# A two-layer decoder step on one core: one-hot tiles of the late expert chunks in bf16, three weight parts, and another order of a late chunk on TensorE

## The chip, the cores and the metric

The kernel runs on one core of a Trainium2 chip. The metric is device time in microseconds (us) of one launch. Engines are named as the profile names them: PE is TensorE (PEld its weight loads), DVE is VectorE, ACT is ScalarE, POOL is GpSimd, SP issues most DMAs. Line numbers (L1366) are lines of the kernel before.

## What is computed

One inference step of a decoder trunk with two layers (gated linear attention, then a recurrent block) for 288 tokens: 256 of a prompt and 32 of eight sample sequences. Each layer ends in a PEER mixer, and the change lies in it alone:

```python
q = (xb @ w_q).astype(f32).reshape(tb, PEER_HEADS, 2, PEER_DHALF)
s = jnp.einsum('thpd,hpnd->thpn', q, sub_keys.astype(f32))
s_top, i_top = lax.top_k(s, PEER_TOPK)             # 16 of 128 keys, two halves, 8 heads
...                                                # cand, cidx: all 256 sums and pair numbers
best, pos = lax.top_k(cand, PEER_TOPK)
idx = jnp.take_along_axis(cidx, pos, axis=-1)      # expert = first key * 128 + second key
g = jax.nn.softmax(best, axis=-1)
act = jax.nn.gelu(jnp.einsum('thkd,td->thk', u_tab[idx], xb).astype(f32))
wgt = (g * act).astype(xb.dtype)
return jnp.einsum('thk,thkd->td', wgt, v_tab[idx])
```

There are 16384 experts of 1024 numbers in each of the tables u and v, and every token uses 128 of them (8 heads of 16, called slots here).

## The kernel before

**All experts for the prompt.** For the 256 prompt tokens the kernel gathers nothing. It multiplies the hidden state with the whole u table, in 128 chunks of 128 experts (a chunk is one first key), and later all weights with the whole v table, also in 128 chunks. A product in full precision is made of three matmuls in fp32r: the operands are cut into a high and a low part, and high*high, high*low and low*high are added up in PSUM. ACT makes the high part of a chunk of the table (`high`, L778, raw to w_hi, 128x1024), then DVE (`low`, L1732) or POOL (L577, L606) makes the low part (raw minus w_hi, to w_lo). w_hi and w_lo have two buffers each, raw has a ring of four, which SP fills by DMA. On PE a u chunk is `u_high` (16 matmuls of 256 columns: L1332 and L1333 eight times in turn, both with w_hi as weights) and `u_low` (8 matmuls, L1337, with w_lo), into the PSUM tile pu. When `u_low` ends, `split_used` lets ACT write the w_hi buffer of two chunks on.

**Early and late chunks.** Chunks 0 to 63 (EARLY) of u are only multiplied. POOL makes the low part of the first 48 of them, DVE that of 48 to 63. Meanwhile DVE does the top-16 searches (`route`, three token tiles), ACT the softmax exponentials at given chunks (EXP_AT), and PE turns the slot lists with tokens to columns (`turn_slots`, three transposes for each of two token tiles, at chunks 20 and 39 in the first layer, 20 and 44 in the second). The 64 late chunks also build the routing weights, four tokens in each: for a token, the 128x128 matrix of weights over (first key, second key) is a product over the 128 slots of two one-hot matrices, the first of them times the softmax weight. So in a late chunk

- DVE writes oh_eq (`first_hot`, L1953, 128x512: number of the column equal to the slot's first key) and oh_b (`second_hot`, L1960, the same for the second key). The numbers of the slots lie in PSUM (pm bank 1);
- ACT writes oh_hi = oh_eq times the high part of the weight (`times_high`, L908, one instruction for each of the four tokens), POOL writes oh_lo = oh_eq times its low part (`times_low`, L616; oh_lo lies in unused columns of hid_split, so the profile calls it hid_split);
- PE sums the pairs: for each token oh_b as weights, oh_hi (L1366) and oh_lo (L1367) as moving operands of 128 columns, into pm bank 2 or 3. The last increments `oh_used`, which frees the one buffer of each one-hot tile;
- DVE multiplies the result into the activations of the four tokens (`times_g`, L1966), ACT applies gelu to the chunk's own dot products in PSUM (`gelu_in_place`, L886), and DVE multiplies them into row c of the activations (`product`, L1971).

The order of a late chunk on PE is: u_high, pair sums, u_low. On ACT it is: times_high for the next chunk, high for the chunk after that, gelu_in_place. The low parts of the late chunks alternate: POOL makes the even ones in two halves (L606) around its oh_lo tiles, DVE the odd ones (L1732, called in `u_late`). All orders are written out by hand; semaphores connect the engines. In the first layer some chunks carry an extra piece, `ada_step` (L1224, the modulation of later norms).

**After the late chunks** come the 128 v chunks (12 matmuls of 512 columns each), in which the weights are the moving data of the same two-part scheme.

## Time and profile before

| | |
|---|---|
| Three timed runs | 2133.85, 2136.32 and 2136.97 us; median 2136.32 us |
| Profiled execution | 2135.08 us, of which the span from first to last instruction is 2132.9 us |
| PE busy | 2067.8 us (97% of the span), 14238 matmuls |
| DVE, ACT, POOL busy | 1501.6, 1250.6 and 802.0 us (70%, 59%, 38%) |
| Late chunks, first layer | first pair sum at 494.0 us |
| Late chunks, second layer | last pair sums at about 1758 us |
| Granted TensorE clock, mean | 0.988 |

The span is that of the trace, and the time of an execution has some 2 us around it. Busy PE time is the time in which at least one matmul is in flight, and a matmul's end is modelled, so the distance between the starts of two matmuls says what one costs: a row that reads 0.28 us can stand 0.12 us before the next.

### The profile page before, as it was taken

What the parts mean: (1) busy time and instruction counts of PE and PEld (TensorE: products, weight loads), DVE (VectorE), ACT (ScalarE), POOL (GpSimd) and SP (SyncE); (2) the same over time, 40 slices, a digit from 0 to 9 for tenths busy, and PEclk for the clock granted to TensorE, in tenths of its full rate; (3) what the DMA queues carried; (4) which work ended last, traced back from release to release, by engine and by line L of the source; (5) the groups of instructions that cost most, each with busy time, mean ns of one, the idle gap of its engine ahead of it and who ended that gap; (6) DMA issues with size and microseconds to landing.
All of it is one profiled execution on the core that took longest, in us unless ns stands there. A gap on an engine that the chain in (4) does not pass through costs nothing.

```text
span 2132.9 us, 40134 instructions
## 1 busy us (share of the span) xinstructions
PE 2067.8 (97%) x14238; PEld 1834.4 (86%) x14238; DVE 1501.6 (70%) x2698; ACT 1250.6 (59%) x2232; POOL 802.0 (38%) x569
## 2 busy tenths in 40 slices
PE   6999899999999999999998989999999999999998
PEld 3778899999999987777778879999999997777776
DVE  3436579736777778878778563996588887787785
ACT  3534444545666667767754634545566666676774
POOL 1010047754555522223302400688366652222330
PEclk9999999999999999999999989999999999999999
DMA  9745447775555678888864544456544447888883
GB/s 346 278 159 178 151 143 251 239 267 196 188 191 189 201 237 294 296 303 297 296 209 127 153 142 149 147 183 192 189 143 143 138 146 261 299 299 296 297 301 114
DMA packets 125494, 459.95 MB, mean 216 GB/s; under 512 B 14016, under 2 KB 14544, under 8 KB 124352
## 3 DMA queue, kind: packets, MB, share of 16 engines
q1 hardware_dynamic: 102976, 377.14, 52.9%
q0 software_dynamic: 21504, 79.53, 10.1%
q10 hardware_dynamic: 896, 1.76, 0.2%
q8 instruction: 68, 1.11, 0.2%
q14 instruction: 50, 0.41, 0.1%
HBM read 449.93 MB, written 8.44 MB: 215 GB/s over the span
## 4 chain that ended last, share of the span: by engine, by line
PE 92%; DVE 4%; DMA 2%; ACT 1%; issue 1%; SPq 0%; POOL 0%; DVEq 0%; ACTq 0%
PE pu L1332 12%; PE pu L1337 11%; PE pm L1408 11%; PE pm L1410 11%; PE pm L1409 11%; PE pu L1333 11%; PE pu L1202 4%; PE pu L1203 4%; PE pu L1204 4%; PE pm L1367 3%; PE pm L1366 2%; PE pm L1224 1%; PE pm L1672 1%; DMA arena<-in_ada 1%; DVE w_lo L1732 1%
## 5 line engine op out<-in xcount | busy, mean ns | idle before, releaser
L778 ACT ACTIVATE w_hi<-raw 128x1024 fp32r<-128x1024 f32 x600 | 634.0, 1057 | 445.7 <-PE pm L1410 225.4
L1732 DVE TENSOR_TENSOR w_lo<-raw,w_hi 128x1024 fp32r<-128x1024 f32 x444 | 572.3, 1289 | 388.2 <-ACT w_hi L778 377.3
L1332 PE MATMUL pu<-hid_split,w_hi 128*128 128x256 f32 x2048 | 500.3, 285 | 0.0
L1333 PE MATMUL pu<-hid_split,w_hi 128*128 128x256 f32 x2048 | 492.4, 280 | 0.0
L1408 PE MATMUL pm<-w_hi,hid_split 128*128 128x512 f32 x1024 | 405.0, 396 | 3.1 <-DVE hid_split L1995 3.1
L1332 PEld LDWEIGHTS pu<-hid_split,w_hi 128*128 128x128 f32 x2048 | 386.3, 189 | 24.5 <-issue 24.5
L1410 PE MATMUL pm<-w_lo,hid_split 128*128 128x512 f32 x1024 | 403.7, 394 | 0.0
L1409 PE MATMUL pm<-w_hi,hid_split 128*128 128x512 f32 x1024 | 402.9, 394 | 0.0
L1333 PEld LDWEIGHTS pu<-hid_split,w_hi 128*128 128x128 f32 x2048 | 386.1, 189 | 0.0
L577 POOL TENSOR_TENSOR w_lo<-raw,w_hi 128x1024 fp32r<-128x1024 f32 x96 | 229.9, 2396 | 188.4 <-ACT w_hi L778 188.4
L1337 PE MATMUL pu<-hid_split,w_lo 128*128 128x256 f32 x2048 | 290.5, 284 | 0.1
L908 ACT ACTIVATE oh_hi<-oh_eq,sel_w 128x128 fp32r<-128x128 bf16 x512 | 163.9, 391 | 166.2 <-PE pm L1367 164.9
L1337 PEld LDWEIGHTS pu<-hid_split,w_lo 128*128 128x128 f32 x2048 | 259.6, 189 | 0.3 <-DVE w_lo L1732 0.3
L1202 PE MATMUL pu<-hid_split,w_hi 128*128 128x288 f32 x736 | 231.0, 314 | 25.1 <-DVE hid_split L1782 15.9
L1408 PEld LDWEIGHTS pm<-w_hi,hid_split 128*128 128x128 f32 x1024 | 192.9, 188 | 70.9 <-issue 18.4
L1410 PEld LDWEIGHTS pm<-w_lo,hid_split 128*128 128x128 f32 x1024 | 193.0, 188 | 43.6
L1203 PE MATMUL pu<-hid_split,w_hi 128*128 128x288 f32 x736 | 222.9, 303 | 0.0
L1204 PE MATMUL pu<-hid_split,w_lo 128*128 128x288 f32 x736 | 222.0, 302 | 0.0
L1409 PEld LDWEIGHTS pm<-w_hi,hid_split 128*128 128x128 f32 x1024 | 193.2, 189 | 33.4
L606 POOL TENSOR_TENSOR w_lo<-raw,w_hi 128x512 fp32r<-128x512 f32 x128 | 165.0, 1290 | 134.0 <-ACT w_hi L778 134.0
L592 POOL DMA_INDIRECT arena<-in_v_tab,sel_w x64 | 110.2, 1721 | 219.6 <-DVE arena L2021 174.4
L616 POOL TENSOR_TENSOR hid_split<-oh_eq,sel_w 128x512 fp32r<-128x512 bf16 x128 | 133.2, 1041 | 124.6 <-PE pm L1367 124.3
(276 smaller groups left out, 2931.5 us busy)
## 6 DMA issues: line engine op xcount, KB each, us to landing
raw<-in_u_tab SPq DMA_DIRECT2D x256, 512.0 KB, 3.6
raw<-in_v_tab SPq DMA_DIRECT2D x256, 512.0 KB, 3.5
raw<-in_ada SPq DMA_DIRECT2D x80, 512.0 KB, 3.7
raw<-in_wq SPq DMA_DIRECT2D x32, 512.0 KB, 3.5
raw<-in_gla_in SPq DMA_DIRECT2D x24, 512.0 KB, 4.7
raw<-in_rg_in SPq DMA_DIRECT2D x20, 512.0 KB, 3.5
arena<-in_ada SPq DMA_DIRECT2D x8, 1024.0 KB, 16.7
arena<-in_gla_state POOLq DMA_DIRECT2D x8, 512.0 KB, 14.0
```

Source lines behind the costliest of these rows:

```text
L577: pool.tensor_tensor(w_lo[:, s % 2, :], raw[:, slot, :], w_hi[:, s % 2, :].bitcast(F32), ALU.subtract).then_inc(lo_pool, 1)
L778: act.activation(w_hi[:, s2, :], raw[:, s4, :], ACT.Copy).then_inc(hi_done, 1)
L1202: mm(out, w_hi[:, s2, cols], r_hi, start=(kk == 0), stop=False)
L1203: mm(out, w_hi[:, s2, cols], r_lo, start=False, stop=False)
L1204: return mm(out, w_lo[:, s2, cols], r_hi, start=False, stop=(stop and kk == n_k - 1))
L1332: mm(pu[:, s, 0:SEQ], w_hi[:, s % 2, kk * P:kk * P + P], hid_hi[:, kk, 0:SEQ], start=(kk == 0), stop=False)
L1333: mm(pu[:, s, 0:SEQ], w_hi[:, s % 2, kk * P:kk * P + P], hid_lo[:, kk, 0:SEQ], start=False, stop=False)
L1337: last = mm(pu[:, s, 0:SEQ], w_lo[:, s2, kk * P:kk * P + P], hid_hi[:, kk, 0:SEQ], start=False, stop=(kk == KD - 1))
L1408: mm(out, hid_lo[:, s, tok], w_hi[:, s % 2, cols], start=start, stop=False)
L1409: mm(out, hid_lo[:, 4 + s, tok], w_hi[:, s % 2, cols], start=False, stop=False)
L1410: last = mm(out, hid_lo[:, s, tok], w_lo[:, s % 2, cols], start=False, stop=stop)
L1732: tt_(w_lo[:, s2 if l2 is None else l2, :], raw[:, s4, :], w_hi[:, s2, :].bitcast(F32), ALU.subtract).then_inc(lo_done, 1)
```

## The change

It does six things.

1. All one-hot tiles are bf16: oh_b, and oh_w with three parts in place of oh_hi and oh_lo. The softmax weight is cut in three bf16 parts, which together are exact, so that PE does 12 matmuls of 128 columns for the pair sums of a chunk (3 for each token) in place of 8. ACT writes the first part (now its scale is the full weight, rounded when it is written), DVE the second and third (`times_rest`, two instructions of 128x512). POOL writes none.
2. The slots' key numbers are turned as bf16 and stored twice, side by side (pair_s, in SBUF), and the second and third weight parts are stored twice too (part_p, in PSUM, two bf16 in a word), so that every operand of DVE's one-hot instructions ends in a dimension of two adjacent bf16 numbers. The column numbers (iota_b) and an identity (ident_b) are copied to bf16 once at the start.
3. To make these, `route` gets seven more DVE instructions for each of the first two token tiles, `turn_slots` does five transposes in place of three, and DVE makes eight copies to pair_s after the second turn.
4. All low parts of the late chunks are POOL's (`late_low`, whole, 128x1024), none DVE's.
5. On PE a late chunk is now u_high, u_low, pair sums. On ACT gelu_in_place comes ahead of high.
6. pick_id and pick_w (the sample tokens' lists) move to other memory.

```diff
@@ tiles @@
-        oh_b = sb("oh_b", [P, TOKS, NKEY], F32R)
-        oh_hi = sb("oh_hi", [P, TOKS, NKEY], F32R)
+        oh_b = sb("oh_b", [P, TOKS, NKEY], BF16)
+        oh_w = sb("oh_w", [P, 3, TOKS, NKEY], BF16)
+        iota_b = sb("iota_b", [P, NKEY], BF16)
+        ident_b = sb("ident_b", [P, P], BF16)
...
+        pair_p = pm[:, 0, SEQ:2 * SEQ].bitcast(BF16).rearrange("p (a n) -> p a n", a=2)
+        part_p = pm[:, 1, :].bitcast(BF16).rearrange("p (a n d) -> p a n d", a=2, d=2)
@@ POOL @@
-                def low_part(i, c, slot, part):
...
-                def times_low(i, c):
...
+                def late_low(i, c, slot):
                     pool.wait_ge(hi_done, i * 4 + (m0 + EARLY + c + 1))
+                    pool.tensor_tensor(w_lo[:, c % 2, :], raw[:, slot, :], w_hi[:, c % 2, :].bitcast(F32),
+                                       ALU.subtract).then_inc(lo_pool, 1)
@@ ACT, u_late @@
                     times_high(i, c + 1)
                     act.wait_ge(split_used, i * 4 + (m0 + EARLY + c + 1))
+                    gelu_in_place(c)
...
-                    gelu_in_place(c)
@@ PE, turn_slots @@
-                    for a, at in enumerate((pm[:, 1, 0:SEQ], pm[:, 1, SEQ:2 * SEQ], pm[:, 0, 0:SEQ])):
-                        last = pe.transpose(at[:, tt * P:tt * P + P], slot[:, a, :], ident)
+                    for a in range(2):
+                        pe.transpose(pair_p[:, a, tt * P:tt * P + P], part_b[:, a, :], ident_b[:])
+                        pe.transpose(pm[:, 1, a * SEQ + tt * P:a * SEQ + tt * P + P], part_d[:, a, :], ident)
+                    last = pe.transpose(pm[:, 0, tt * P:tt * P + P], part_f[:, 0, :], ident)
@@ PE, u_late @@
                     u_high(s % 4)
+                    pe.wait_ge(lo_pool, i * 4 + (lay * POOL_ALL + POOL_LOWS + s + 1))
+                    u_low(s % 4, s % 2)
...
-                        mm(out, oh_b[:, t, :], oh_hi[:, t, :], start=True, stop=False)
-                        last = mm(out.rearrange("p (a n) -> p a n", a=4), oh_b[:, t, :], oh_lo[:, t], start=False, stop=True)
+                        for part in range(3):
+                            last = mm(out, oh_b[:, t, :], oh_w[:, part, t, :], start=(part == 0), stop=(part == 2))
                     last.then_inc(oh_used, 1)
-                    if s % 2 == 0:
-                        pe.wait_ge(lo_pool, i * 2 + (lay * POOL_ALL + POOL_LOWS + s // 2 + 1))
-                    else:
-                        pe.wait_ge(lo_done, i * 2 + (l0 + EARLY - POOL_LOWS + s // 2 + 1))
-                    u_low(s % 4, s % 2)
@@ DVE, route (token tiles 0 and 1) @@
+                    dve.tensor_copy(part_b[:, 0:2, :], slot[:, 0:2, :])
+                    link(dve.tensor_copy(part_2[:, :, 0], slot[:, 2, :]))
+                    link(dve.tensor_copy(part_f[:, 0, :], part_2[:, :, 0]))
+                    link(tt_(part_f[:, 1, :], slot[:, 2, :], part_f[:, 0, :], ALU.subtract))
+                    link(dve.tensor_copy(part_2, bc(part_f[:, 1, :], P, SLOTS, 2)))
+                    link(dve.tensor_copy(part_f[:, 2, :], part_2[:, :, 0]))
+                    tt_(part_3, bc(part_f[:, 1, :], P, SLOTS, 2), bc(part_f[:, 2, :], P, SLOTS, 2),
+                        ALU.subtract).then_inc(slot_ready, 1)
@@ DVE, peer @@
-                link(dve.tensor_copy(sel_w[:, 0, 0:SEQ], pm[:, 0, 0:SEQ]))
-                tt_(sel_w[:, 1, 0:SEQ], pm[:, 0, 0:SEQ], sel_w[:, 0, 0:SEQ].bitcast(F32), ALU.subtract).then_inc(sel_ready, 1)
+                dve.tensor_copy(sel_w[:], pm[:, 0, 0:SEQ])
+                for a in range(2):
+                    for c in range(4):
...
+                        last = dve.tensor_copy(
+                            pair_s[:, c * TOKS:c * TOKS + TOKS, a * 32:a * 32 + 32].rearrange("p t (i d) -> p t i d", d=2),
+                            src.unsqueeze(3).to_broadcast([P, TOKS, 16, 2]))
+                link(last)
+                dve.nop().then_inc(sel_ready, 1)
...
-                    tt_(oh_eq[:], numbers, bc(pm[:, 1, bass.ds(i * 16 + c * TOKS, TOKS)], P, TOKS, NKEY),
-                        ALU.is_equal).then_inc(eq_ready, 1)
+                    tt_(by_two(oh_eq[:]), numbers, key_of(i, c, 0), ALU.is_equal).then_inc(eq_ready, 1)
...
+                def times_rest(i, c):
+
+                    dve.wait_ge(eq_ready, i * 4 + (g0 + c + 1))
+                    for part in range(2):
+                        last = tt_(by_two(oh_w[:, part + 1]), by_two(oh_eq[:]), weight_of(i, c, part), ALU.mult)
+                    last.then_inc(oh_lo_ready, 1)
...
                     if final < 2:
                         second_hot(i, c + 1)
-                    if c % 2 == 0:
-                        low(i * 4 + (m0 + EARLY + c + 1), slot, 1)
+                        times_rest(i, c + 1)
```

The order on PE in a late chunk of the first layer, before (L1332 and L1333 are u_high's last two matmuls here, L1337 is u_low):

```order
L1332 MATMUL pu<-hid_split,w_hi 128x256
L1333 MATMUL pu<-hid_split,w_hi 128x256
L1366 MATMUL pm<-oh_hi,oh_b 128x128
L1367 MATMUL pm<-hid_split,oh_b 128x128
L1366 MATMUL pm<-oh_hi,oh_b 128x128
L1367 MATMUL pm<-hid_split,oh_b 128x128
L1366 MATMUL pm<-oh_hi,oh_b 128x128
L1367 MATMUL pm<-hid_split,oh_b 128x128
L1366 MATMUL pm<-oh_hi,oh_b 128x128
L1367 MATMUL pm<-hid_split,oh_b 128x128
L1337 MATMUL pu<-hid_split,w_lo 128x256 x8
```

The same place in the changed kernel, where u_high is L1316 and L1317, u_low L1321 and the pair sums L1353:

```order
L1316 MATMUL pu<-hid_split,w_hi 128x256
L1317 MATMUL pu<-hid_split,w_hi 128x256
L1321 MATMUL pu<-hid_split,w_lo 128x256 x8
L1353 MATMUL pm<-oh_w,oh_b 128x128 x12
L1316 MATMUL pu<-hid_split,w_hi 128x256
```

The low part is now needed ahead of the pair sums, and there are 12 of these.

DVE in the second layer, from the last turn's results to the low parts of chunks 48 to 63, before:

```order
L1940 COPY sel_w<-arena 128x32
L1943 CAST sel_w<-pm 128x256
L1944 TENSOR_TENSOR sel_w<-pm,sel_w 128x256
L1953 TENSOR_TENSOR oh_eq<-const,pm 128x512
L1960 TENSOR_TENSOR oh_b<-const,pm 128x512
L1732 TENSOR_TENSOR w_lo<-raw,w_hi 128x1024 x16
```

The same place after, where `low` is L1713:

```order
L1926 COPY coef<-arena 128x32
L1929 COPY sel_w<-pm 128x256
L1933 COPY pair_s<-pm 128x4x32 x8
L1960 TENSOR_TENSOR oh_eq<-iota_b,pair_s 128x512
L1966 TENSOR_TENSOR oh_b<-iota_b,pair_s 128x512
L1972 TENSOR_TENSOR oh_w<-oh_eq,pm 128x512 x2
L1713 TENSOR_TENSOR w_lo<-raw,w_hi 128x1024 x16
```

Eight copies and two products stand ahead of the first low part, and one subtraction is gone.

## Rows read from the trace of the kernel before

**Rows 1.** The chain of waits of the page, by engine.

```profile
PE 92%; DVE 4%; DMA 2%; ACT 1%; issue 1%; SPq 0%; POOL 0%; DVEq 0%; ACTq 0%
```

**Rows 2.** Busy time by engine (us, instructions), clock, DMA; 100 us of late chunks, second layer.

```profile
1600.00:1700.00 100.00, 100.00 (x863) 100.00 (x862) 82.57 (x123) 66.99 (x162) 62.00 (x54) 1.00 0.45 141
```

**Rows 3.** Timeline (start, length, engine, line): one late chunk on PE, second layer.

```profile
1603.15 0.28 PE L1332 MATMUL pu<-hid_split,w_hi 128*128 128x256 f32 x1
...
1605.04 0.22 PE L1366 MATMUL pm<-oh_hi,oh_b 128*128 128x128 f32 x1
1605.09 0.28 PE L1367 MATMUL pm<-hid_split,oh_b 128*128 128x128 f32 x1
...
1605.77 0.28 PE L1367 MATMUL pm<-hid_split,oh_b 128*128 128x128 f32 x1
1605.88 1.16 PE L1337 MATMUL pu<-hid_split,w_lo 128*128 128x256 f32 x8
1606.87 0.28 PE L1332 MATMUL pu<-hid_split,w_hi 128*128 128x256 f32 x1
```

**Rows 4.** Timeline of PE: an early chunk, second layer, and the start of the next.

```profile
1473.16 0.28 PE L1332 MATMUL pu<-hid_split,w_hi 128*128 128x256 f32 x1
...
1475.97 0.28 PE L1332 MATMUL pu<-hid_split,w_hi 128*128 128x256 f32 x1
```

**Rows 5.** Timeline of PE: three transposes of a turn, and the matmul behind them.

```profile
1464.35 0.49 PE L1327 MATMUL pm<-const,arena 128*128 128x128 f32 x3
1464.60 0.36 PE L1332 MATMUL pu<-hid_split,w_hi 128*128 128x256 f32 x1
```

**Rows 6.** Timeline: what follows the pair sums of Rows 3 on ACT, DVE and POOL.

```profile
1606.18 0.69 DVE L1960 TENSOR_TENSOR oh_b<-const,pm 128x512 fp32r<-128x512 f32 x1 [0.54 <-PE pm L1367]
1606.23 1.28 ACT L908 ACTIVATE oh_hi<-oh_eq,sel_w 128x128 fp32r<-128x128 bf16 x4 [1.22 <-PE pm L1367]
...
1606.79 1.62 DVE L1732 TENSOR_TENSOR w_lo<-raw,w_hi 128x1024 fp32r<-128x1024 f32 x1
1607.42 1.05 ACT L778 ACTIVATE w_hi<-raw 128x1024 fp32r<-128x1024 f32 x1
...
1608.54 1.28 POOL L606 TENSOR_TENSOR w_lo<-raw,w_hi 128x512 fp32r<-128x512 f32 x1 [1.22 <-ACT w_hi L778]
```

**Rows 7.** Timeline of ACT: a gelu in place with w_hi's copy behind it.

```profile
1756.12 0.36 ACT L886 ACTIVATE pu<-pu 128x256 f32<-128x256 f32 x1
1756.42 1.04 ACT L778 ACTIVATE w_hi<-raw 128x1024 fp32r<-128x1024 f32 x1
```

**Rows 8.** Line L577 (ns min/median/max): whole low parts on POOL.

```profile
L577 POOL TENSOR_TENSOR w_lo<-raw,w_hi x96: 2347/2396/2417, 277.7 to 1471.7; 128x1024 fp32r<-128x1024 f32 x96
```

**Rows 9.** Groups by line, with shape: DVE's other work in a late chunk.

```profile
L1966 DVE TENSOR_TENSOR arena<-arena,pm 128x512 f32<-128x512 f32 x72 | 48.7, 677 | 0.0
...
L1971 DVE TENSOR_TENSOR arena<-arena,pu 128x256 f32<-128x256 f32 x72 | 29.8, 414 | 23.3 <-ACT pu L886 23.2
```

**Rows 10.** Timeline: ada_step's matmuls in a late chunk of the first layer.

```profile
648.31 0.62 PE L1224 MATMUL pm<-raw,cond 128*9 128x256 f32 x8
```

**Rows 11.** Timeline of DVE, second layer: from the last softmax to chunk 48.

```profile
1473.51 0.19 DVE L1918 TENSOR_REDUCE arena<-arena 128x2 f32<-128x32 f32 x1 [11.80 <-ACT arena L891]
...
1474.82 0.42 DVE L1943 CAST sel_w<-pm 128x256 fp32r<-128x256 f32 x1
1475.27 0.42 DVE L1944 TENSOR_TENSOR sel_w<-pm,sel_w 128x256 fp32r<-128x256 f32 x1
1475.61 0.68 DVE L1953 TENSOR_TENSOR oh_eq<-const,pm 128x512 bf16<-128x512 f32 x1
...
1476.80 2.35 DVE L1732 TENSOR_TENSOR w_lo<-raw,w_hi 128x1024 fp32r<-128x1024 f32 x2
```

**Rows 12.** Timeline, second layer: DVE's last step for token tile 0, and its turn on PE.

```profile
1387.53 1.56 DVE L1920 TENSOR_TENSOR arena<-arena 128x128 f32<-128x128 f32 x1
...
1396.46 0.49 PE L1327 MATMUL pm<-const,arena 128*128 128x128 f32 x3
```

More of the change, by code:

```diff
@@ L283, in build_step @@
         slot_s = area(27072, 3, PICKS)
-        pick_id, pick_w = sel_w[:, 0, SEQ:T].bitcast(U32), sel_w[:, 1, SEQ:T].bitcast(F32)
+        pick_s = coef[:].rearrange("p k b -> p (k b)")
+        pick_id, pick_w = pick_s[:, 0:PICKS].bitcast(U32), pick_s[:, PICKS:2 * PICKS]
+        pair_s = nc.alloc_sbuf_tensor_at("pair_s", [P, 2 * KD, 2 * T], BF16, offset=hid_at)[:, :, 2 * SEQ:2 * T]
+        part_f = area(27264, 3, SLOTS)
+        part_b = area(27648, 2 * SLOTS // 2, dt=BF16).rearrange("p (a n) -> p a n", a=2)
+        part_d = area(27776, 2, SLOTS)
+        part_2, part_3 = [area(27776 + SLOTS * n, SLOTS, dt=BF16).rearrange("p (n d) -> p n d", d=2) for n in range(2)]
         pick_u, pick_g, pick_wa, sum4 = [ada_row[:, n * PICKS:n * PICKS + PICKS] for n in range(4)]
-        oh_lo = hid_split[:, :, SEQ:T].rearrange("p (t a) n -> p t a n", t=TOKS)
         def v_turned(kk):
@@ L406, in u_freed @@
         def u_freed(eng, lay, c):
-            late = (c - EARLY) // 2 + 1
             if c < POOL_LOWS:
@@ L601, in peer_pool @@
                     pick(n)
-                def low_part(i, c, slot, part):
-                    half = slice(part * (D // 2), part * (D // 2) + D // 2)
+                def late_low(i, c, slot):
                     pool.wait_ge(hi_done, i * 4 + (m0 + EARLY + c + 1))
-                    last = pool.tensor_tensor(w_lo[:, c % 2, half], raw[:, slot, half], w_hi[:, c % 2, half].bitcast(F32),
-                                              ALU.subtract)
-                    if part:
-                        last.then_inc(lo_pool, 1)
@@ L620, in late_two @@
-                def late_two(i, c, slot, final=False):
-                    times_low(i, c + 1)
-                    if not final:
-                        low_part(i, c + 2, slot, 0)
-                        times_low(i, c + 2)
-                        low_part(i, c + 2, slot, 1)
-                times_low(0, 0)
-                for part in range(2):
-                    low_part(0, 0, u_load(lay, EARLY)[0], part)
+                    pool.tensor_tensor(w_lo[:, c % 2, :], raw[:, slot, :], w_hi[:, c % 2, :].bitcast(F32),
+                                       ALU.subtract).then_inc(lo_pool, 1)
@@ L630, in peer_pool @@
                 if lay == 0:
-                    for c in range(0, LATE, 2):
-                        late_two(0, c, u_load(0, EARLY + c + 2)[0] if c + 2 < LATE else 0, c + 2 == LATE)
-                else:
-                    with pool.Fori(0, LATE // 4 - 1) as i:
-                        for c in (0, 2):
-                            late_two(i, c, (c + 2) % 4)
-                    late_two(LATE // 4 - 1, 0, 2)
-                    late_two(LATE // 4 - 1, 2, 0, True)
+                    for c in range(LATE):
+                        late_low(0, c, u_load(0, EARLY + c)[0])
+                else:
+                    with pool.Fori(0, LATE // 4) as i:
+                        for c in range(4):
+                            late_low(i, c, c)
@@ L907, in times_high @@
                     for t in range(TOKS):
-                        last = act.activation(oh_hi[:, t, :], oh_eq[:, t, :], ACT.Copy,
-                                              scale=sel_w[:, 0, bass.ds(i * 16 + (c * TOKS + t), 1)].bitcast(F32))
+                        last = act.activation(oh_w[:, 0, t, :], oh_eq[:, t, :], ACT.Copy,
+                                              scale=sel_w[:, bass.ds(i * 16 + (c * TOKS + t), 1)])
                     last.then_inc(oh_hi_ready, 1)
@@ L1942, in peer, with key_of, weight_of, by_two @@
                 dve.wait_ge(slot_t, lay * 2 + 2)
[L1943 to L1946 removed]
+                dve.tensor_copy(sel_w[:], pm[:, 0, 0:SEQ])
+                for a in range(2):
+                    for c in range(4):
+                        src = pair_p[:, a, :].rearrange("p (i c t) -> p c t i", c=4, t=TOKS)[:, c]
+                        last = dve.tensor_copy(
[3 more added lines that the diff above has]
+                dve.nop().then_inc(sel_ready, 1)
+                numbers = iota_b[:].rearrange("p (x d) -> p x d", d=2).unsqueeze(1).to_broadcast([P, TOKS, NKEY // 2, 2])
+                def key_of(i, c, a):
+                    at = pair_s[:, c % 4 * TOKS:c % 4 * TOKS + TOKS, bass.ds(i * 2 + (a * 32 + c // 4 * 2), 2)]
+                    return at.unsqueeze(2).to_broadcast([P, TOKS, NKEY // 2, 2])
+                def weight_of(i, c, part):
+                    return part_p[:, part, bass.ds(i * 16 + c * TOKS, TOKS), :].unsqueeze(2).to_broadcast(
+                        [P, TOKS, NKEY // 2, 2])
+                def by_two(tile):
+                    return tile.rearrange("p t (x d) -> p t x d", d=2)
                 def first_hot(i, c):
```

47 lines of the change are left out of this document (19 added, 28 removed).

## The prediction

> **What bounds the kernel now.** I read the chain of waits first: 92% of it is PE work [rows 1]. Then the busy time by stretch: in 100 us of late chunks PE is busy for all 100 us at a granted clock of 1.00, so its upper level of 2.4 GHz, while DVE has 82.57 us, ACT 66.99 and POOL 62.00 [rows 2]. So a late chunk costs what PE needs for it, and the timeline gives the parts: from 1603.15 to 1606.87 it is 3.72 us, namely 1.89 for the 16 matmuls of u_high (to 1605.04), 0.84 for the 8 pair sums (to 1605.88), 0.99 for the 8 of u_low [rows 3]. An early chunk, the same without pair sums, takes 2.81 us [rows 4]. The pair sums thus cost 3.72 - 2.81 = 0.91 us. Within them starts are (1605.77 - 1605.09) / 6 = 0.113 us apart, but the second starts 0.05 us after the first, whose predecessor had 256 columns [rows 3]. So 128 columns stream in some 0.055 us, and the rest of 0.113 is the wait for the next 128 columns of weights.
>
> **PE's share of the change.** A late chunk becomes 2.81 + 12x, x being the distance of two bf16 pair sums. From below x is 0.055, the streaming. From above it is 0.113, if a column of bf16 weights loads no faster than one of four bytes. Between them stands a row: three transposes, also 128 columns of weights each, pass in 1464.60 - 1464.35 = 0.25 us, 0.083 each [rows 5], so 0.113 is no constant of the load. I take 0.056, because the load is what is late today, and a bf16 column has half the bytes (half of 0.113 is 0.056). A chunk is then 2.81 + 0.67 = 3.48 us, 0.24 less than now. With 0.083 it is 3.81, with 0.113 it is 4.17. The change pays on PE only while x is below 0.91 / 12 = 0.076.
>
> The Trainium skill (TensorE: Matmul & The Clock Gate, section Weight-path perf modes) says that 128 columns of weights of a type other than FP32 are loaded by a fast path, about twice as fast as measured there; this agrees with my choice, and no run here shows it yet. The same page, section Back-to-back issue gap, gives 81 ns for each matmul of 128 columns in a sustained stream of loads and matmuls; by that a chunk would be 2.81 + 0.97 = 3.78 us and the kernel slower, and this is the first rival below.
>
> **What else stands on the loop.** The new order asks for the low part earlier. Let S be the start of the last pair sum of chunk c (1605.77 in [rows 3]). ACT starts its one-hot products at 1606.23, S + 0.46, and is at the w_hi copy 1.19 later (1607.42) [rows 6]; the gelu that now comes first takes 0.30 [rows 7]; POOL starts its low part 1.12 after the copy's start (1608.54) [rows 6] and needs 2.40 for a whole one [rows 8]; 0.07 for the signal to PE, as from the copy's end to POOL (1608.47 to 1608.54). Sum: S + 5.54 for u_low(c+2). PE would want it at S + x + 2.81 (chunk c+1 without pair sums) + 12x + 1.87 (u_high, 2/3 of 2.81) = S + 5.41. So with x at 0.056 PE is 0.13 late: the loop over two chunks is 5.54 + 0.94 (u_low) + 11x = 7.10 us, 3.55 a chunk, rather than 3.48. Today POOL has only half of these low parts, and DVE's are not in two halves; the loop gets its slack from the pair sums that stand ahead of u_low. Now that cover is gone.
>
> In the first layer half of the late chunks carry an ada_step of at least 0.62 us on PE [rows 10]. Two chunks with one such step are 6.96 + 0.62 = 7.58 on PE, above 7.10, so the loop is hidden there. By the table of the ada chunks in the code they leave runs of five chunks in each 16 without one; so 20 of its 64 chunks go at 3.55 and 44 gain the full 0.24.
>
> DVE. Today's one-hot instruction costs (1476.80 - 1475.61) / 2 = 0.60 us, an instruction of half its elements 0.34 (1475.61 - 1475.27) [rows 11]. If pairs of bf16 are taken at two a cycle, DVE's list for a chunk is 4 x 0.34 + 0.60 + 0.42 (durations 677 and 414 ns [rows 9], the first overlapped as 0.60) + 0.2 of waits = 2.6 us; at one a cycle throughout 4 x 0.60 + 1.2 = 3.6 us. DVE starts it at S + 0.41 (1606.18 [rows 6]), so the last third of the weights is ready by S + 1.1 to 2.3, and the pair sums want it at S + 2.9. Two instructions in each chunk now read both operands from SBUF while POOL works: DVE's low part took 1.62 us beside POOL's tile [rows 6], and 2.35 / 2 = 1.18 without [rows 11]. That is 0.44 us for 1.04 us of common time, so I add 0.1 to 0.3 for the two. I expect 2.8 us, below 3.55, and no cost; the highest, 3.9 us, is a rival. The Trainium skill (VectorE: DVE Perf Modes, The perf-mode tier table) has tensor_tensor at one element a cycle when an operand is in PSUM, and times_rest has its weights there. By that rule DVE needs 2.8 + 2 x 0.26 = 3.3 us, still under the loop, so only the sum at chunk 48 below would change, by 0.5.
>
> ACT's list is 1.19 + 0.30 + 0.95 = 2.4 us, as now. POOL's is 2.40 in place of 1.04 + 1.28: it fits. The loads by SP are released by POOL's low part alone; the raw slot is wanted four chunks on, over 10 us later, and I take nothing for it (a landing that is late in the ada runs could take 0 to 4 us in all).
>
> **Work outside the loop.**
> - Seven more instructions in route for each of two token tiles, some 2 us each, up to 5 where the tensor_tensor beside POOL is held up as L1920 is (1.56 us [rows 12]). DVE idles 11.80 us ahead of the last softmax in the second layer [rows 11], and tile 0 is done 1396.46 - 1389.09 = 7.4 us before PE turns it [rows 12]. Hidden; in the first layer, where ada_step makes the chunks longer, too.
> - Second layer, chunk 48. DVE's low part starts at 1476.80, 1.98 us after the first copy to sel_w (1474.82), and ends at about 1477.98; PE, which began the chunk at 1475.97 [rows 4], wants it 1.87 later, at 1477.84. There is no slack. After the change the stretch is 0.34 for the copy, 8 x 0.2 for the copies to pair_s (128 elements; 0.34 is the price of 256), 0.2 of link and nop, 4 x 0.34 for the one-hots and the rests = 3.5. So 1.5 us are added, all of it on the path (bounds 1.0 and 3.0). The low parts that follow take 1.2 us against 2.81 of PE, so DVE is at once ahead again. In the first layer the same work has DVE idle behind it.
> - Turns: 4 x 2 transposes more at 0.083 to 0.11 [rows 5] = 0.7 to 0.9, on PE. Take 0.8.
> - The two bf16 copies at the start stand ahead of DVE's wait for x: nothing. The end of the stage: pair sums come last, DVE has made the v low part by then, and the activations' product follows. It costs up to 0.5 us a layer, or nothing; taken as nothing.
>
> **Sum.** Second layer 64 x (3.72 - 3.55) = 10.9 us gained. First layer 44 x 0.24 + 20 x 0.17 = 14.0. Lost 1.5 + 0.8 = 2.3. Net 22.6 us less. The span goes from 2132.9 to 2110, the profiled execution from 2135.1 to 2112.5. That execution lies 1.2 us under the median of 2136.3, so the time forecast is 2114 us. If the loop doesn't bind, all 128 chunks gain 0.24, net 28 us, 2108. At x = 0.053 and no losses, 2103.
>
> **The rivals.**
> - *The weight load still sets the distance of the pair sums (slower).* Its place is the 12 matmuls of each late chunk, and it decides from x = 0.076 up. For: today the load is what is late, and there are now 12 loads for 8. Against: half the bytes. At 0.083 the time is +128 x 0.09 + 2.3 = +14, 2150; at 0.113 +128 x 0.45 + 2.3 = +60, 2196. Chance 0.18, half of it on each.
> - *The loop through ACT and POOL is longer than I have it (little or no gain).* If POOL is slowed by DVE's bf16 reads, from 2.40 to 2.75, two chunks need 7.45, 3.72 each: no gain in the second layer and in 20 chunks of the first, 10 in the rest, and 2.3 lost: 2128. Against: POOL's low parts range only from 2347 to 2417 ns, whatever DVE did [rows 8]. With a smaller slowing the time lies between 2118 and 2128. Chance 0.14.
> - *DVE doesn't take two elements a cycle, so the bf16 tiles don't do what they are laid out for.* Its list is 3.6 to 3.9 us then. It binds at 3.7 to 3.9 a chunk: from 2136 to 2158. Against: nothing in the trace shows a bf16 pair instruction; the time for 256 elements shows only that cost goes by elements. Chance 0.08.
>
> **How the numbers follow.** The forecast, with loop binding or not, 2103 to 2120, has 0.60. About 0.2% (4.3 us) is what a measurement of this kernel can tell from no change. Faster by more: 0.60 + 0.14 - 0.03 = 0.71. Within it: 0.03 + 0.03 = 0.06. Slower: 0.18 + 0.05 = 0.23. The range 2103 to 2150 leaves out the load at 0.113 and the worst of DVE, some 0.13. The forecast's own range is 2103 to 2120.
>
> **What will show it.** Right: starts of L1353's matmuls 0.055 to 0.06 us apart; chunks of the second layer 3.55 us apart, with PE idle some 0.07 a chunk ahead of L1321 on POOL's w_lo; DVE's one-hots at about 0.4 us in duration; one wait of PE of about 1.6 us ahead of u_low of chunk 48 in the second layer. Wrong: starts 0.08 us apart or more; one-hots still at 0.68; POOL's low parts above 2.45; waits of ACT for u_tab that grow.

## The result and the profile after

The changed kernel takes 2163.8 us (median; 2163.3 to 2165.3), the kernel before 2136.0 us (2133.9 to 2137.0) on the same chip: ratio 1.013, 95% interval 1.012 to 1.015. It is slower by 1.3% where 1% faster was forecast (2114 us), and 14 us above the upper end of the range given, 2150.

PE's busy time and the chain of waits, from the page of the changed kernel:

```profile
PE 2065.5 (95%) x14758; PEld 1813.5 (84%) x14758; DVE 1585.1 (73%) x2934; ACT 1251.1 (58%) x2232; POOL 818.4 (38%) x441
...
PE 67%; DVE 11%; issue 10%; POOL 7%; ACT 2%; DMA 2%; SPq 0%; POOLq 0%; DVEq 0%; ACTq 0%
```

PE was 92% of the chain [rows 1] and is 67%. The busy time of 100 us of late chunks (PE, PEld, DVE, ACT, POOL, granted clock):

```profile
1600.00:1700.00 100.00, 92.17 (x888) 88.03 (x887) 85.27 (x148) 62.81 (x150) 60.21 (x25) 1.00 0.40 126
```

PE, 100.00 there before [rows 2], now stands idle for 8 us at the same granted clock of 1.00. One round of the timeline (start, duration; in brackets the idle time before and its releaser) shows for whom it waits:

```profile
1618.88 0.83 PE L1353 MATMUL pm<-oh_w,oh_b 128*128 128x128 bf16 x12
1618.92 2.37 POOL L609 TENSOR_TENSOR w_lo<-raw,w_hi 128x1024 fp32r<-128x1024 f32 x1 [1.24 <-ACT w_hi L758]
1619.15 2.43 DVE L1960 TENSOR_TENSOR oh_eq<-iota_b,pair_s 128x512 bf16<-128x512 bf16 x1
...
1621.48 1.11 PE L1321 MATMUL pu<-hid_split,w_lo 128*128 128x256 f32 x8
1621.50 0.41 DVE L1983 TENSOR_TENSOR arena<-arena,pu 128x256 f32 x1
1621.71 1.28 ACT L888 ACTIVATE oh_w<-oh_eq,sel_w 128x128 bf16<-128x128 bf16 x4 [2.87 <-DVE oh_eq L1960]
...
1623.15 0.83 PE L1353 MATMUL pm<-oh_w,oh_b 128*128 128x128 bf16 x12 [0.56 <-ACT oh_w L888]
1623.20 1.04 ACT L758 ACTIVATE w_hi<-raw 128x1024 fp32r<-128x1024 f32 x1
...
1624.32 2.50 POOL L609 TENSOR_TENSOR w_lo<-raw,w_hi 128x1024 fp32r<-128x1024 f32 x1 [3.02 <-ACT w_hi L758]
...
1624.37 0.38 PE L1316 MATMUL pu<-hid_split,w_hi 128*128 128x256 f32 x1 [0.39 <-ACT w_hi L758]
```

The first one-hot (L1960) starts 0.23 us behind POOL's low part and takes 2.43 us. It ends at 1621.58, 0.29 after POOL (1621.29). ACT has waited 2.87 us for it, so its products, its next w_hi copy and POOL's next low part come late, and PE waits at L1353 and L1316. All instructions of this line, and of two others (count, min/median/max in ns):

```profile
L1960 DVE TENSOR_TENSOR oh_eq<-iota_b,pair_s x128: 407/414/2462, 422.6 to 1781.4; 128x512 bf16<-128x512 bf16 x128
```

```profile
L1966 DVE TENSOR_TENSOR oh_b<-iota_b,pair_s x128: 405/680/2483, 424.2 to 1784.0; 128x512 bf16<-128x512 bf16 x128
```

```profile
L1972 DVE TENSOR_TENSOR oh_w<-oh_eq,pm x256: 401/407/417, 424.5 to 1784.7; 128x512 bf16<-128x512 bf16 x128
```

All three do 512 bf16 elements. The one with an operand in PSUM always takes 0.41 us, the two with both in SBUF up to 2.48. In the whole trace 127 one-hots start with more than 0.3 us of a POOL instruction still to go, and every one of them ends 0.28 to 0.29 us behind POOL. The same happens in route, in the second layer. DVE's rows, then POOL's:

```profile
1387.58 2.30 DVE L1905 CAST arena<-arena 128x128 f32<-128x128 bf16 x1
...
1390.23 2.46 DVE L1907 CAST arena<-arena 128x256 bf16<-128x256 f32 x1
...
1392.99 2.63 DVE L1909 TENSOR_TENSOR arena<-arena 128x256 bf16<-128x256 f32 x1
```

```profile
1387.34 2.45 POOL L581 TENSOR_TENSOR w_lo<-raw,w_hi 128x1024 fp32r<-128x1024 f32 x1 [0.42 <-ACT w_hi L758]
1390.15 2.40 POOL L581 TENSOR_TENSOR w_lo<-raw,w_hi 128x1024 fp32r<-128x1024 f32 x1 [0.36 <-ACT w_hi L758]
1392.96 2.38 POOL L581 TENSOR_TENSOR w_lo<-raw,w_hi 128x1024 fp32r<-128x1024 f32 x1 [0.41 <-ACT w_hi L758]
```

Each ends 0.09 to 0.28 us behind a POOL instruction. The seven instructions take 8.5 us a tile (1387.09 to 1395.54). With that the 11.80 us of idle time of [rows 11] are gone, DVE makes sel_w at 1476.94 in place of 1474.82, and at chunk 48 PE has (two u_low):

```profile
1481.80 2.08 PE L1321 MATMUL pu<-hid_split,w_lo 128*128 128x256 f32 x8 [4.34 <-DVE w_lo L1713]
...
1487.09 1.53 PE L1321 MATMUL pu<-hid_split,w_lo 128*128 128x256 f32 x8
```

The stall is 4.3 us. Behind it the u_high matmuls start 0.213 us apart in place of 0.117, until about 1488.4: the granted clock is 0.50 there, the lower level of 1.2 GHz, worth 2.9 us (1.0 and 0.4 in these two groups, 16 x 0.096 in between).

**Where the 30.6 us went**, by starts on PE (both executions were profiled once; the last v matmul moved from 2117.3 to 2147.9):

| stretch | before | after | difference |
|---|---|---|---|
| first layer, first to last pair sum | 259.2 | 257.7 | -1.5 |
| second layer, first u_high to first pair sum | 183.1 | 192.6 | +9.5 |
| second layer, first to last pair sum | 235.0 | 255.3 | +20.3 |
| everything else | | | +2.3 |

The 9.5 are 4.3 of stall, 2.9 of clock, 1.4 at the turns (1.1 of it a wait for route's last instruction), and 0.9 because the first pair sum now stands behind a u_low. Of everything else, 2.9 us are lost behind the second layer's last pair sum, and some tenths are won in other places:

```profile
1785.34 0.83 PE L1353 MATMUL pm<-oh_w,oh_b 128*128 128x128 bf16 x12 [0.50 <-DVE oh_w L1972]
1789.36 0.77 PE L1389 MATMUL pm<-w_hi,hid_split 128*128 128x512 f32 x1 [3.19 <-DVE hid_split L2006]
1789.93 0.63 PE L1390 MATMUL pm<-w_hi,hid_split 128*128 128x512 f32 x1
```

PE idles 3.19 us ahead of the first v matmul, where it was 1.53 in the kernel before; a u_low of 0.94 us no longer stands behind the last pair sums. The granted clock is then 0.50 until 1795.2: from the start of the first v matmul to that of the 16th there are 6.23 us where there were 3.55.

### The profile page after: what moved, and what is told of

The parts are those of the page before. It is cut to its first block, busy times and chain, and to the rows that moved or that the text cites. A ratio compares the mean times of both kernels' runs of the same rounds, so it can differ in the third digit from the quotient of the medians.

```text
span 2163.5 us, 41064 instructions
## 1 busy us (share of the span) xinstructions
PE 2065.5 (95%) x14758; PEld 1813.5 (84%) x14758; DVE 1585.1 (73%) x2934; ACT 1251.1 (58%) x2232; POOL 818.4 (38%) x441
## 4 chain that ended last, share of the span: by engine, by line
PE 67%; DVE 11%; issue 10%; POOL 7%; ACT 2%; DMA 2%; SPq 0%; POOLq 0%; DVEq 0%; ACTq 0%
PE pm L1389 11%; PE pm L1391 11%; PE pm L1390 11%; POOL w_lo L609 6%; PE pu L1321 5%; PE pu L1316 5%; PE pu L1317 4%; PE pu L1182 4%; PE pu L1184 4%; PE pu L1183 4%; DVE arena L1819 2%; PE pm L1353 2%; DVE arena L1816 1%; PE pm L1653 1%; PE pm L1204 1%
## 5 line engine op out<-in xcount | busy, mean ns | idle before, releaser
L1713 DVE TENSOR_TENSOR w_lo<-raw,w_hi 128x1024 fp32r<-128x1024 f32 x380 | 467.0, 1229 | 393.6 <-ACT w_hi L758 382.7
L1316 PE MATMUL pu<-hid_split,w_hi 128*128 128x256 f32 x2048 | 509.1, 289 | 6.2 <-ACT w_hi L758 6.2
L1317 PE MATMUL pu<-hid_split,w_hi 128*128 128x256 f32 x2048 | 493.6, 280 | 0.0
L1316 PEld LDWEIGHTS pu<-hid_split,w_hi 128*128 128x128 f32 x2048 | 386.9, 189 | 33.6 <-issue 22.4
L609 POOL TENSOR_TENSOR w_lo<-raw,w_hi 128x1024 fp32r<-128x1024 f32 x128 | 311.5, 2439 | 266.2 <-ACT w_hi L758 266.1
L1317 PEld LDWEIGHTS pu<-hid_split,w_hi 128*128 128x128 f32 x2048 | 387.0, 189 | 0.0
L581 POOL TENSOR_TENSOR w_lo<-raw,w_hi 128x1024 fp32r<-128x1024 f32 x96 | 230.3, 2399 | 189.3 <-ACT w_hi L758 189.3
L1321 PE MATMUL pu<-hid_split,w_lo 128*128 128x256 f32 x2048 | 288.2, 283 | 11.8 <-POOL w_lo L609 7.5
L1321 PEld LDWEIGHTS pu<-hid_split,w_lo 128*128 128x128 f32 x2048 | 261.4, 189 | 18.1 <-POOL w_lo L609 13.4
L888 ACT ACTIVATE oh_w<-oh_eq,sel_w 128x128 bf16<-128x128 bf16 x512 | 163.9, 391 | 192.4 <-DVE oh_eq L1960 98.2
L596 POOL DMA_INDIRECT arena<-in_v_tab,coef x64 | 110.0, 1719 | 219.5 <-DVE arena L2032 174.3
L1182 PEld LDWEIGHTS pu<-hid_split,w_hi 128*128 128x128 f32 x736 | 142.1, 193 | 39.7 <-DVE hid_split L1763 17.3
```

Source lines behind the costliest of these rows:

```text
L609: pool.tensor_tensor(w_lo[:, c % 2, :], raw[:, slot, :], w_hi[:, c % 2, :].bitcast(F32), ALU.subtract).then_inc(lo_pool, 1)
L1182: mm(out, w_hi[:, s2, cols], r_hi, start=(kk == 0), stop=False)
L1316: mm(pu[:, s, 0:SEQ], w_hi[:, s % 2, kk * P:kk * P + P], hid_hi[:, kk, 0:SEQ], start=(kk == 0), stop=False)
L1317: mm(pu[:, s, 0:SEQ], w_hi[:, s % 2, kk * P:kk * P + P], hid_lo[:, kk, 0:SEQ], start=False, stop=False)
L1321: last = mm(pu[:, s, 0:SEQ], w_lo[:, s2, kk * P:kk * P + P], hid_hi[:, kk, 0:SEQ], start=False, stop=(kk == KD - 1))
L1713: tt_(w_lo[:, s2 if l2 is None else l2, :], raw[:, s4, :], w_hi[:, s2, :].bitcast(F32), ALU.subtract).then_inc(lo_done, 1)
```

## The experiments

"Held" means here that an instruction makes no progress until another one has ended. Theory A: a DVE instruction that reads both operands from SBUF does not run slower beside POOL's tensor_tensor, it is held until that has ended. Theory B: the order is the cause: with u_low ahead of the pair sums the loop through ACT and POOL is too long, and DVE's long instructions only fill its slack. The stretches, in us (columns 4 and 5 are from first to last pair sum, column 6 from the second layer's first u_high to its first pair sum); each ratio is against the kernel before, run beside it. The stretches are those of one profiled execution each. e_psum, which e_nolow's expectation names, is the changed kernel with the numbers cast to bf16 in PSUM for both layers; it gave no result, and e_psum2 and e_both stand in its place.

| kernel | time, us | ratio (interval) | first layer | second layer | ahead of it |
|---|---|---|---|---|---|
| changed | 2163.8 | 1.0134 (1.0120 to 1.0149) | 257.7 | 255.3 | 192.6 |
| e_nolow | 2124.9 | 0.9959 (0.9944 to 0.9973) | 247.4 | 225.3 | 191.3 |
| e_f32 | 2192.2 | 1.0272 (1.0255 to 1.0289) | 271.0 | 267.8 | 191.9 |
| e_order | 2145.9 | 1.0056 (1.0039 to 1.0073) | 254.0 | 241.4 | 190.2 |
| e_psum2 | 2135.0 | 1.0003 (0.9993 to 1.0012) | 257.7 | 225.6 | 191.6 |
| e_half | 2133.8 | 0.9995 (0.9985 to 1.0005) | 249.3 | 235.4 | 191.4 |
| e_sel | 2161.8 | 1.0124 (1.0107 to 1.0141) | 257.6 | 255.3 | 186.3 |
| e_route | 2167.6 | 1.0159 (1.0142 to 1.0176) | 257.7 | 255.3 | 192.9 |
| e_both | 2127.5 | 0.9961 (0.9949 to 0.9974) | 247.4 | 225.6 | 191.5 |
| e_psum_order | 2126.2 | 0.9957 (0.9943 to 0.9972) | 253.7 | 224.5 | 191.9 |
| e_both_sel | 2119.1 | 0.9930 (0.9918 to 0.9942) | 247.5 | 225.5 | 186.2 |
| e_best | 2117.7 | 0.9923 (0.9910 to 0.9935) | 248.9 | 225.4 | 186.4 |
| e_last | 2114.2 | 0.9898 (0.9881 to 0.9914) | 248.8 | 224.5 | 185.3 |

**e_nolow: POOL's instruction all but taken away** (32 of its 1024 columns are made, the rest of the low part is left out).

```diff
-                    pool.tensor_tensor(w_lo[:, c % 2, :], raw[:, slot, :], ...
+                    pool.tensor_tensor(w_lo[:, c % 2, 0:32], raw[:, slot, 0:32], ...
```

> The changed kernel with POOL's low part of the late chunks cut to 32 of its 1024 columns (the rest of the low part of these chunks is left out, PE multiplies what stands in the buffer). Both theories: DVE's one-hots all at 0.41 us, chunks at PE's own 3.48 us in the second layer; time 2108 to 2125. It gives the floor of what POOL's instruction costs in either way: theory A says that e_psum comes within 5 us of it, theory B that e_psum stays more than 30 above it.

It came at 2124.9, the upper end of the range. In the late chunks no one-hot is longer than 0.43 us and PE has no idle time (seen from 1540 to 1740). It is the floor for the two stretches in the new order, and tells nothing between the theories.

**e_f32: the same operands, numbers in float32.**

```diff
-                numbers = iota_b[:].rearrange(...)
+                numbers = iota.rearrange(...)
```

> The changed kernel, but the one-hots compare the bf16 pair numbers with the float32 numbers in SBUF: still two SBUF operands, no longer all of two bytes, one element a cycle. Theory A in its narrow form (only instructions that go at two elements a cycle are held): L1960 and L1966 take 0.67 to 1.1 us, none over 1.3; time 2120 to 2135. Theory A in its wide form (any two SBUF operands are held): durations up to 2.5 us as before, time 2160 to 2175. Theory B (loop through ACT and POOL): 2156 to 2168.

Slower still: the wide form of A. DVE's and POOL's rows, from its timeline:

```profile
1605.62 2.70 DVE L1966 TENSOR_TENSOR oh_b<-const,pair_s 128x512 bf16<-128x512 f32 x1
1609.51 1.60 DVE L1960 TENSOR_TENSOR oh_eq<-const,pair_s 128x512 bf16<-128x512 f32 x1
```

```profile
1605.39 2.37 POOL L609 TENSOR_TENSOR w_lo<-raw,w_hi 128x1024 fp32r<-128x1024 f32 x1 [3.37 <-ACT w_hi L758]
1608.11 2.45 POOL L609 TENSOR_TENSOR w_lo<-raw,w_hi 128x1024 fp32r<-128x1024 f32 x1 [0.34 <-ACT w_hi L758]
```

Alone the instruction takes 0.68. POOL ends at 1607.76 and 1610.56, DVE at 1608.32 and 1611.11, both 0.55 later, though one began 2.1 us and the other 1.0 us before POOL's end. So the duration is what is left of POOL's instruction plus DVE's own, less 0.1. All 127 one-hots that start with more than 0.3 us of POOL's instruction to go end 0.55 us behind it. The hold does not need the fast rate. I had the time too low (2160 to 2175); each one-hot is also 0.26 longer by itself, and the stretches are 0.20 us a chunk longer.

**e_order: the old order on PE** (`u_low` back behind the pair sums, three parts and bf16 kept).

> The changed kernel with the old order on PE: high part, pair sums, low part. Theory A: the hold on DVE and ACT's wait for oh_eq stay (over 60 us of wait), the pair sums are wanted earlier, time 2150 to 2180. Theory B (the order is the cause): 2112 to 2130.

2145.9 is in neither range. The order matters, 18 us, while DVE's first one-hots still take a mean of 1.31 us in the second layer and ACT still waits for them (49 us from 1540 to 1740). What it is worth without the hold is seen in e_psum_order.

**e_psum2: no hold in the second layer.** The bits of the 128 bf16 numbers are copied to a PSUM bank and read from there, in the second layer alone.

```diff
+        iota_at = pm[:, 0, 0:NKEY // 2]
...
+                if lay:
+                    last = dve.tensor_copy(iota_at, iota_b[:].bitcast(F32))
...
-                numbers = iota_b[:].rearrange(...)
+                numbers = (iota_at.bitcast(BF16) if lay else iota_b[:]).rearrange(...)
```

> The changed kernel, but in the second layer (not in the first) the 128 numbers of both one-hots are read from PSUM, in place of SBUF, so that no instruction of the late loop on DVE reads both operands from SBUF there. Theory A (a DVE instruction with both operands in SBUF is held by POOL's tensor_tensor): the one-hots of the second layer take 0.41 to 0.45 us each, those of the first stay at a mean above 1.0; ACT's waits for oh_eq vanish in the second layer; its stretch from first to last pair sum goes from 255.3 us to 226 to 230, near the 225.3 without POOL's low part; time 2163.8 - 27 = about 2137 (2133 to 2141). Theory B (the loop through ACT and POOL in the new order): the stretch stays above 245, time 2152 to 2165.

This decides it. The second one-hot in each layer (first, second), from the answers on its tile:

```profile
L1969 DVE TENSOR_TENSOR oh_b<-iota_b,pair_s x64: 409/814/2483, 435.5 to 751.2; 128x512 bf16<-128x512 bf16 x64
```

```profile
L1969 DVE TENSOR_TENSOR oh_b<-pm,pair_s x64: 411/425/427, 1486.3 to 1758.5; 128x512 bf16<-128x512 bf16 x64
```

The second layer's stretch falls by 29.7 us to 225.6, 0.3 from the floor, with POOL's low part whole (2.39 us) and the new order in place. The first layer, where the one-hots are as they were, stays at 257.7 to the tenth. Theory B falls: the new order alone does not make the loss. PE's own chunk is now to be seen:

```profile
1604.07 0.84 PE L1354 MATMUL pm<-oh_w,oh_b 128*128 128x128 bf16 x12
1604.14 2.39 POOL L610 TENSOR_TENSOR w_lo<-raw,w_hi 128x1024 fp32r<-128x1024 f32 x1 [1.18 <-ACT w_hi L759]
1604.72 0.36 PE L1317 MATMUL pu<-hid_split,w_hi 128*128 128x256 f32 x1
1604.92 0.28 PE L1318 MATMUL pu<-hid_split,w_hi 128*128 128x256 f32 x1
1605.04 0.28 PE L1317 MATMUL pu<-hid_split,w_hi 128*128 128x256 f32 x1
1605.05 0.42 DVE L1969 TENSOR_TENSOR oh_b<-pm,pair_s 128x512 bf16<-128x512 bf16 x1 [1.24 <-PE pm L1354]
...
1606.69 1.11 PE L1322 MATMUL pu<-hid_split,w_lo 128*128 128x256 f32 x8
...
1607.64 0.56 PE L1354 MATMUL pm<-oh_w,oh_b 128*128 128x128 bf16 x7
```

It takes 1607.64 - 1604.07 = 3.57 us. The 12 pair sums take 0.65 (0.67 forecast). What is above the forecast's 3.48 stands behind them: the first u_high matmul holds PE for 0.20 where the next holds it for 0.12. And DVE's second one-hot (1605.05) falls into POOL's instruction (1604.14 to 1606.53): with both operands in SBUF it would be held for 1.5 us (an estimate: 1606.53 - 1605.05).

**e_half: POOL's instruction in two halves**, `w_lo[:, c % 2, h]` for two slices h of 512 columns.

> The changed kernel with POOL's late low part in two instructions of 512 columns (1.29 us each by the kernel before), DVE's work unchanged. Theory A, if DVE is let in between two POOL instructions: no one-hot longer than about 1.4 to 1.7 us, mean of the first one-hot from 1.13 to about 0.8, time 2140 to 2156. Theory A, if POOL's next instruction goes first: durations up to 2.5 us as before, time 2164 to 2172 (0.1 to 0.2 us more for each low part). Theory B: 2164 to 2176, since POOL's part of the loop grows.

2133.8, better than forecast (2140 to 2156): DVE gets in between the halves (in the late chunks the first one-hot takes at most 0.45 us and the second 1.45). The second layer then runs into the loop through ACT and POOL of which theory B spoke:

```profile
1602.08 2.75 POOL L610 TENSOR_TENSOR w_lo<-raw,w_hi 128x512 fp32r<-128x512 f32 x2 [0.92 <-ACT w_hi L760]
...
1604.88 1.20 PE L1323 MATMUL pu<-hid_split,w_lo 128*128 128x256 f32 x8
...
1612.34 1.21 PE L1323 MATMUL pu<-hid_split,w_lo 128*128 128x256 f32 x8
```

u_low starts 0.05 us after POOL's end, and two chunks take 7.46 us. The prediction's loop of 7.10 with 2.72 for POOL in place of 2.40 gives 7.42.

**e_sel: the sel_w block behind the low parts of chunks 48 to 51.**

```diff
                 for c in range(POOL_LOWS, EARLY):
                     low(m0 + c, u_load(lay, c)[0], c % 2)
+                    if c == POOL_LOWS + 3:
+                        dve.wait_ge(slot_t, lay * 2 + 2)
+                        dve.tensor_copy(sel_w[:], pm[:, 0, 0:SEQ])
...
+                        first_hot(0, 0)
+                        second_hot(0, 0)
+                        times_rest(0, 0)
```

> The changed kernel with the block on DVE that makes sel_w, pair_s and the first one-hots put behind the low parts of chunks 48 to 51 in place of ahead of them. If the stall of 4.3 us ahead of PE's low part of chunk 48 in the second layer, and the fall of the granted clock behind it, come from that block: the stall falls below 0.6, the first pair sum of the second layer comes at about 1524 in place of 1530.7, time 2163.8 - 7 = 2157 (2155 to 2159). If DVE's copies in route ahead of it are the cause: the stall stays above 2, time 2160 to 2164.

The stall at chunk 48 falls to 0.8 us and the clock stays up: 6.3 us less ahead of the second layer's pair sums. The time falls by 2.0 only, short of the 2155 to 2159 expected. In this trace the part between the layers is 3 us longer, at a granted clock of 0.95 rather than 0.96 from 1110 to 1340, and its four times lie at 2158 to 2160 and at 2163 to 2164. Between e_both and e_both_sel the gain is there in full.

**e_route: route's five copies as tensor_tensor max(x, x).**

> The changed kernel with the five copies that route gained (types changed, or numbers doubled) written as tensor_tensor max(x, x) on the same tiles. If copies and casts are held by POOL's tensor_tensor because of their fast mode: durations fall from 2.3 to 2.6 us to 0.4 to 0.8 while the route of a tile ends 5 us sooner; the second layer's turns come 1 us sooner, the stall at chunk 48 shrinks from 4.3 to about 2; time 2159 to 2162. If any DVE instruction with SBUF operands alone is held for as long: no change, 2163 to 2165.

No gain, 3.8 us slower and above both ranges; why it is slower stays open (its two stretches are those of the changed kernel). Three of them, with 128 elements, still take 2.51, 2.37 and 2.35 us in the second layer's first tile. So from SBUF to SBUF the copies and the tensor_tensor are both held, in bf16 and in f32, and writing one as the other doesn't help.

**e_both and e_both_sel: no hold in either layer, without and with e_sel's move.** The numbers, the second part (doubled) and the third (stored once) share a PSUM bank; the product with the third goes at 0.68 us in duration in place of 0.41.

> The changed kernel with no two-SBUF-operand instruction of DVE in the late loop of either layer: the numbers and the second weight part (doubled) and the third (stored once) share a PSUM bank; the product with the third part then goes at one element a cycle (0.60 in place of 0.34 us). Theory A: first layer's stretch from first to last pair sum 257.7 -> 247 to 249 (247.4 without POOL's low part), second layer's 255.3 -> 225.5 to 226.5; the loss at chunk 48 stays; time 2163.8 - 10 - 29 = 2125 (2122 to 2128). If DVE's list, now about 3.1 us, became the bound: stretches above 230 and 250, time above 2130.

> e_both with the block on DVE that makes sel_w, pair_s and the first one-hots behind the low parts of chunks 48 to 51. Alone this move took 6.3 us out of the stretch from the second layer's first u_high to its first pair sum (192.6 to 186.3), though its time fell by 2 only, and its trace has 3 us more between the layers at a lower granted clock. Theory: 2125 - 6 = 2119 (2116 to 2122), faster than the kernel before by 0.6 to 0.8%. If the move's gain is given back elsewhere: 2122 to 2125.

Both stretches are at the floor (247.4 and 225.6), both times lie in the ranges given, and the move brings its 6 us.

**e_best: numbers in PSUM in the second layer, halves in the first, and the move.**

> The changed kernel with the numbers in PSUM in the second layer, POOL's low part in two halves in the first layer, and the sel_w block behind the low parts of chunks 48 to 51. By the stretches of the runs that did one of these alone: first layer 249.3, second 225.6, 6 less at chunk 48: 2163.8 - 8.4 - 29.7 - 6.3 = 2119.4 (2117 to 2123); at most 2 us above e_both_sel. If the three don't add: above 2125.

The three add up (2119.4 forecast, 2117.7 measured). It is not to be told from e_both_sel.

**e_psum_order and e_last: the old order once more, on e_psum2 and on e_both_sel.**

> e_psum2 with the old order on PE: high part, pair sums, low part. Theory A: with the hold gone in the second layer the order on PE does not matter there, since PE has no idle in either: its stretch stays 225.5 to 227, time 2133 to 2137 with the first layer at 254 to 258 (254.0 in e_order). Theory B in what is left of it (the new order costs by itself, as e_order's 18 us against the changed kernel suggest): second layer's stretch below e_psum2's 225.6, by 3 or more.

> e_both_sel with the old order on PE: high part, pair sums, low part. In e_psum_order that order was worth 1.1 us in the layer without the hold (224.5 for 225.6), and 4.0 in the one with it. Theory A: both stretches 1 us shorter than in e_both_sel (246.4 and 224.5), time 2117 (2114.5 to 2120), not to be told from e_both_sel's 2119.1. Theory B's last form (the new order costs several us in the first layer even without the hold): first stretch below 244, time below 2114.

Without the hold the old order is worth 1.1 us in the second layer (225.6 to 224.5), with it 4.0 in the first (257.7 to 253.7). So the new order makes the kernel feel the hold more, and costs little by itself in the stretches. e_psum_order's 2126.2 is below the range given: 9 us under e_psum2 where its stretches account for 5. Of the rest, 2.6 us lie between the layers and 1.4 behind the second layer's last pair sum; there PE idles 1.12 us ahead of the first v matmul in place of 2.09 and the granted clock stays at 1.00, while e_psum2's is 0.50 for 3.4 us. e_last is the fastest at 2114.2, just below its range (2114.5 to 2120), 1.0% below the kernel before and 2.3% below the changed one. By its stretches it should be level with e_both_sel, within 1 us. The two profiled executions are 3.1 us apart, 2.0 of them ahead of the first pair sum, where the kernels do not differ; what the 4 us of the medians are stays open.

## Why the prediction was wrong

- **PE's share: right.** Starts of L1353 are 0.055 us apart (forecast 0.056). A bf16 load shows 98 ns and one of four bytes 189. That bf16 weights load about twice as fast is what the Trainium skill (TensorE: Matmul & The Clock Gate, section Weight-path perf modes) says, and the trace agrees. The 81 ns a matmul of the Trainium skill (TensorE: Matmul & The Clock Gate, section Back-to-back issue gap) are not what the trace shows, and the first rival did not come. The chunk was mis-sized by 0.09: 3.57 for 3.48. Most of it is the first 256-column matmul behind the pair sums, 0.20 for 0.12. It was 0.17 behind the f32 pair sums of the kernel before (the 0.99 for the 8 of u_low in [rows 3], 0.94 elsewhere), which the 0.91 for the pair sums took in and 12x leaves out; so the change of type can be no more than some 0.03 of it.
- **DVE's list: the step that failed.** "so I add 0.1 to 0.3 for the two", and with it "no cost". Measured is a mean of 1.13 and 0.91 us for instructions of 0.41, so 1.2 us a chunk, up to 2.07 in one. And it is paid on the path from the first one-hot through ACT's products and w_hi copy to POOL's low part, which the sum of DVE's list does not see. The price was taken from the right row and read wrongly: L1732 took 1.62 us from 1606.79 [rows 6], and I took the 0.44 above 1.18 as a slowdown over 1.04 us of common time. The common time was 0.53 us (1606.79 to 1607.32). The rows of POOL beside it and beside L1920 [rows 12], in the kernel before, which I had not set against DVE's ends, and a pair in which the hold was there in full size:

```profile
1606.28 1.04 POOL L616 TENSOR_TENSOR hid_split<-oh_eq,sel_w 128x512 fp32r<-128x512 bf16 x1 [1.42 <-PE pm L1367]
```

```profile
1386.55 2.39 POOL L577 TENSOR_TENSOR w_lo<-raw,w_hi 128x1024 fp32r<-128x1024 f32 x1 [0.38 <-ACT w_hi L778]
```

```profile
1426.44 2.40 DVE L1902 TENSOR_TENSOR arena<-arena 128x128 f32<-128x128 f32 x1
```

```profile
1426.30 2.39 POOL L577 TENSOR_TENSOR w_lo<-raw,w_hi 128x1024 fp32r<-128x1024 f32 x1 [0.41 <-ACT w_hi L778]
```

  POOL ended at 1607.32 and L1732 at 1608.41: it waited for POOL's end and then took its own 1.1. L1920 ended at 1389.09, POOL's low part at 1388.94. L1902, 128 elements, took 2.40 us and ended at 1428.84, POOL at 1428.69; the same line took 0.39 once (at 321.81). A slowdown is paid in proportion to DVE's own work, small for a 0.34 us instruction; a hold is paid by what is left of POOL's, and the change made that 2.40 us in one piece in every chunk, where it was 1.28 or 1.04.
- **POOL's durations** hardly grew (2.44 us on average for L609, 2.40 forecast). The second rival's evidence, POOL alone, could not show the hold, since POOL's share of it is small. It is there, though: 47 of the 128 took 2.49 us or more, and at the start of each of these a one-hot was in flight on DVE.

```profile
527.14 0.42 DVE L1966 TENSOR_TENSOR oh_b<-iota_b,pair_s 128x512 bf16<-128x512 bf16 x1
```

```profile
527.25 2.58 POOL L609 TENSOR_TENSOR w_lo<-raw,w_hi 128x1024 fp32r<-128x1024 f32 x1 [2.92 <-ACT w_hi L758]
```

  So the one that starts later waits for the other, and what it waits is the other's length: short for POOL, long for DVE.
- **The loop of 3.55 us: right in its terms**, as e_half shows, but hidden just behind PE's 3.57.
- **DVE at two elements a cycle: right**, with an operand in PSUM too. There the entry of the Trainium skill (VectorE: DVE Perf Modes, section The perf-mode tier table), one element a cycle, is not what the trace shows: L1972 takes 0.41 us, and 0.68 when its weights are stored once (e_both).
- **Route: up to 5 us, and hidden, failed** by the same misreading: 8.5 us a tile, of which 1.1 us showed at the second layer's first turn and 2.1 at chunk 48.
- **Chunk 48:** the place was right, and so was the longer list of DVE (3.6 us to the low part, 3.5 forecast, 1.98 before). The stall was not: 4.3 us for 1.5. It is 1.6 for the list, 2.1 because DVE came late from route, 0.5 because PE came to the chunk earlier (1475.43 for 1475.97), and 0.1 that was there before. The clock behind the stall, 2.9 more, I had not counted.
- **The end of the stage,** taken as nothing, cost 2.9 us in the second layer, most of it by the clock.
- **The sum.** Of the 14.0 and 10.9 us forecast for the two stretches, e_both gives 11.8 and 9.4. The gain on PE was real; the hold took 10.3 and 29.7 of it back, by e_both's stretches against the changed kernel's. Without the hold in the late loop the forecast would still have been missed: e_both takes 2127.5, 3.7 us more than forecast in the stretches and 6.1 more ahead of the second layer's (8.4 for 2.3). The 0.23 that I gave to "slower" rested on the weight load and on DVE's rate, and neither was seen, so it earns no credit. The low end of the range, 2103, should be 2101 by its own terms (128 chunks at 0.274 less).
